# Attention activations taken two heads at a time, and LRU residual updates shared between VectorE and ScalarE with GpSimd

## The chip, the cores and the metric

The kernel runs on all 8 cores of one Trainium2 chip. Each core computes one of the 8 sequences of the batch; the cores exchange nothing. The time is that of the slowest core, in device microseconds (us), for one execution. Engines are named as in the profile: PE (TensorE), ACT (ScalarE), DVE (VectorE), POOL (GpSimd), SP (SyncE).

## What is computed

A trunk of two layers over x of 2048 tokens by 1024 channels. Each layer is: a half-step SwiGLU feed-forward (FFN, 2816 wide), a token mixer, another half-step FFN; each of the three is preceded by an RMSNorm with shift and scale from a conditioning vector, and its output is added to x through a gate. Layer 0 mixes with stick-breaking attention (16 heads of 64), layer 1 with a gated recurrence (RG-LRU, 1280 wide). The two mixers, cut to what matters:

```python
# layer 0: stick-breaking attention, per head, s < t
z = q @ k.T                                  # q scaled by 1/8
log_keep = where(mask, log_sigmoid(-z), 0)
later = reverse_cumsum(log_keep) - log_keep
w = where(mask, exp(log_sigmoid(z) + later), 0)
o = w @ v;  x = x + g * (o @ w_o)
# layer 1: RG-LRU
gate, xb = split(h @ w_in);  xc = causal_conv4(xb)
r, i = sigmoid(blockdiag(xc) ...)
a = exp(log_a(r));  b = sqrt(1 - a*a) * (i * xc)
hs[t] = a[t] * hs[t-1] + b[t]
x = x + g * ((gelu(gate) * hs) @ w_out)
```

## The kernel before

Everything is channels by tokens: `xT` (float32) and `hT` (bfloat16) hold 8 blocks of 128 channels by 2048 tokens in SBUF for the whole run. Weights stream through three slots (`w_get`), whose DMAs are issued on POOL's queue in the order of the program. A small dependency tracker (`Buf`, `Prog.op`) inserts waits: a reader waits for the last writer, a writer for the last writer and the readers. Only PE is excused from waiting for its own earlier instructions; ACT, DVE and POOL wait for their own results too. Each engine runs its instructions in program order.

**Attention (`attn_phase`).** Four head groups of four heads. A group first computes q, k and v (PE), then for each of four 512-token query chunks it walks the key blocks kb from the last (4*qc+3) down to 0, so 4, 8, 12 and 16 iterations, 40 in a group and 160 in all. The first three blocks of a chunk are on the diagonal and 128, 256 and 384 columns wide; all others are 512 wide (112 of the 160; the fourth block is 512 wide and also masked). Heads are numbered s_ = 0..3. One iteration does for each head: `zmm` (PE, z into bank s_%2, so heads 0 and 2 share bank 0 and heads 1 and 3 bank 1), `e_op` (ACT, e_sb = exp z; on diagonal blocks a DVE multiply by `tri`), `sp_op` (ACT, sp_sb = ln(1+e)), `r1_op` (PE, adds to the running sum in bank 2+s_), `E_op` (ACT, exp of that bank into E_sb), `w_op` (DVE, w_sb = e_sb*E_sb), `o_op` (PE, w times v into bank 6 or 7) and `r2_op` (PE, completes the running sum). Their order in the program (L694 to L724) is e0 e1, z2 z3, sp0 sp1, r1 of 0 and 1, e2 e3, then z0 and z1 of the next block, sp2 sp3, r1 of 2 and 3, E0..E3, w0..w3, then o0 o1 r2(0) r2(1) o2 o3 r2(2) r2(3). So on PE the matmuls z2 and z3 of a block stand behind all o and r2 of the block before.

**LRU (`lru_phase`).** Ten steps (two halves of 1024 tokens, five pairs of 128-channel blocks). The loop at L925 runs for step i: B1a (gate matmuls, ACT Square), A2a of i+1 (convolution on DVE), A1 of i+2 (input matmuls, ACT copies), B1b (gelu of i), A2b of i+1 (gate matmuls and sigmoids; ACT Exp; four POOL multiplies `ib*xc` and `ra*ra`; ACT Sqrt of `xc`), B2 (DVE `yT = ggB*hsB`), B3 (below), A2c (DVE `ib*xc`) and A3 (DVE scan) of i+1. B3 runs over 8 output blocks o and 2 token chunks tch: two matmuls into bank 6 or 7 in turn (tch 0 always in one bank, tch 1 in the other), then `resid_update`, one DVE instruction per tile, xT += bank * gate column. These are 16 tiles per step, 160 in all.

The helper `ACT` is L372, two-input DVE or POOL operations (`TT`) L375, `STT` L385, matmuls L360 and L363.

Of the kernel before, what the change touches and what calls it, by code (L numbers as in the profile page):

```python
# [4 lines left out]

F32 = mybir.dt.float32
# [239 lines left out]
def build(cfg, stages=None, final=True, plan=None):  # L246
# [340 lines left out]
    def attn_phase(l, j):  # L587
        sub = 1
        sub_norm(sub)
        with tl("qT", [128, 2, S], BF16) as qT, tl("kT", [128, 2, S], BF16) as kT, \  # L590
# [13 lines left out]
            for hg in range(D // 256):  # L604
# [36 lines left out]
                for qc in range(NT):  # L641
# [16 lines left out]

                    def e_op(s_, kb):
                        jd, cst = geom(kb)  # L660
                        zb = s_ % 2
                        ACT(e_sb[:, s_, cst:512], banks[zb][:, cst:512], AF.Exp, [bb[zb]], [eb[s_]])
                        if jd >= 0:
                            TT(dve, e_sb[:, s_, cst:cst + 128], e_sb[:, s_, cst:cst + 128], tri[:, :], ALU.mult,
                               [eb[s_], cb], [eb[s_]])

                    def sp_op(s_, kb):
                        jd, cst = geom(kb)
                        ACT(sp_sb[:, s_, cst:512], e_sb[:, s_, cst:512], AF.Ln, [eb[s_]], [spb[s_]], bias=1.0, scale=1.0)

# [66 lines left out]
    def lru_phase(l, j):  # L737
# [10 lines left out]
        NTH = TH // 512  # L748
        with tl("xbp0", [128, TH + 4], F32) as xbp0, tl("xbp1", [128, TH + 4], F32) as xbp1, \
                tl("xc0", [128, TH], F32) as xc0, tl("xc1", [128, TH], F32) as xc1, \  # L750
                tl("xcb0", [128, TH], BF16) as xcb0, tl("xcb1", [128, TH], BF16) as xcb1, \
                tl("ra0", [128, TH], F32) as ra0, tl("ra1", [128, TH], F32) as ra1, \
                tl("ib0", [128, TH], F32) as ib0, tl("ib1", [128, TH], F32) as ib1, \
                tl("yT", [128, 2, TH], BF16) as yT, tl("wri", [128, 2 * KR * 128], BF16) as wri, \
                tl("lt", [128, KR], F32) as lt, tl("halo", [128, KR, 4], F32) as halo, \
                tl("hlast", [128, KR], F32) as hlast, \
                tl("hsB0", [128, TH], F32) as hsB0, tl("hsB1", [128, TH], F32) as hsB1, \
                tl("ggB0", [128, TH], F32) as ggB0, tl("ggB1", [128, TH], F32) as ggB1:
# [143 lines left out]
            def B3(it):  # L902
# [160 lines left out]
```

How the kernel before makes its waits and increments, by code:

```python
                def body(h, e=e):  # L166
                    for r in e.recs:
                        if r.kind == "wait":
                            h.wait_ge(r.sem, r.val)
                        elif r.kind == "dma":
                            for ins in r.fn(h):
                                ins.then_inc(r.sem, 16)
                        else:
                            ins = r.fn(h)
                            if r.inc:
                                ins.then_inc(e.sem, 1)
```

## Time and profile before

| | us |
|---|---|
| median of 2 runs | 4582.42 (4573.88 and 4590.96) |
| the profiled execution, device time | 4590.47 |
| its span on the slowest core (core 7) | 4588.9 |
| spans of the 8 cores | 4542.0 to 4588.9 |
| PE busy | 3488.5 (76%) |
| DVE busy | 1776.6 (39%) |
| ACT busy | 1644.6 (36%) |
| POOL busy | 281.7 (6%) |

Busy times are sums over the whole span, in which FFN stages alternate with the mixers; they say nothing of which engine sets the time inside one stage. In a line of the timeline the first number is the start in us from the span's start, the second the length of the merged group, "x4" the number of instructions in it, and the bracket the idle time of that engine before it with what ended it. The mean time of an instruction counts from its start to its end; where consecutive instructions overlap, a group of four is shorter than four means. PEclk is the clock granted to TensorE as a share of 2.4 GHz.

### The profile page before, as it was taken

Reading aid. Unit: us, or ns where it says so; the run is one execution under the profiler, and the core shown is the slowest. Engines: PE = TensorE matmul, PEld = TensorE weight load, DVE = VectorE, ACT = ScalarE, POOL = GpSimd, SP = SyncE. Lnnn points to the kernel's source line nnn. Section 1 sums busy time; section 2 is a strip of 40 time slices with the busy share of each in tenths; the row PEclk is TensorE's granted clock in tenths of the full one; section 3 lists DMA queues with packets and bytes.
Section 4 is the critical chain, followed back from the end, with each engine's and each line's share of the span. In section 5 each row is a group of like instructions: output and inputs, shape, how many; then the busy total and the mean of one; then the engine's idle time right before and its main releaser. Section 6 shows DMA issues by size and latency. Waiting matters only on the chain.

```text
span 4588.9 us, 51284 instructions; the slowest of 8 cores (4542.0 to 4588.9 us)
## 1 busy us (share of the span) xinstructions
PE 3488.5 (76%) x14992; PEld 1361.4 (30%) x14992; DVE 1776.6 (39%) x2644; ACT 1644.6 (36%) x2980; POOL 281.7 (6%) x265
## 2 busy tenths in 40 slices
PE   3599976886887777687579995999926555399993
PEld 2244433112211311311134442444402111144442
DVE  1322343333334233333433224233347878523334
ACT  1301024772675378177430113200154444320012
POOL 0010000000000000000000000000002222000000
PEclk9999987668668778767889997999958777699996
DMA  7266321003100300400213222133202222213311
GB/s 145 33 80 82 45 29 19 1 1 46 19 1 5 60 1 1 65 1 1 37 14 42 28 35 35 19 50 42 25 9 37 32 28 28 28 19 51 42 15 73
DMA packets 219915, 152.18 MB, mean 33 GB/s; under 512 B 6656, under 2 KB 211968, under 8 KB 219648
## 3 DMA queue, kind: packets, MB, share of 16 engines
q0 software_dynamic: 214608, 131.84, 21.7%
q1 hardware_dynamic: 5040, 17.06, 1.1%
q8 instruction: 134, 2.20, 0.2%
q14 instruction: 133, 1.09, 0.1%
HBM read 272.32 MB, written 8.39 MB: 61 GB/s over the span
## 4 chain that ended last, share of the span: by engine, by line
PE 62%; DVE 14%; ACT 10%; issue 9%; DMA 4%; DVEq 1%; ACTq 0%; POOL 0%; SPq 0%; POOLq 0%
PE bank L363 51%; PE bank L360 10%; DVE xT L385 3%; DVE w_sb L375 3%; ACT sq L372 2%; ACT sp_sb L372 2%; ACT hT L372 2%; DMA wslot<-mod_w 2%; DVE inv L500 2%; DVE ntmp L385 2%; ACT E_sb L372 2%; DVE yT L375 1%; DVE hsB L858 1%; DMA wslot<-sb_w_qkv 1%; ACT e_sb L372 1%
## 5 line engine op out<-in xcount | busy, mean ns | idle before, releaser
L363 PE MATMUL bank<-hT,wslot 128*128 128x512 bf16 x6784 | 1512.6, 386 | 131.9 <-ACT xbp L372 81.5
L363 PEld LDWEIGHTS bank<-hT,wslot 128*128 128x128 bf16 x6784 | 671.9, 99 | 966.4 <-issue 196.7
L372 ACT ACTIVATE sg<-bank 128x512 f32<-128x512 f32 x352 | 209.7, 597 | 1443.4 <-PE bank L363 1443.3
L385 DVE SCALAR_TENSOR_TENSOR xT<-bank,gsc,xT 128x512 f32<-128x512 f32 x672 | 498.2, 750 | 379.3 <-PE bank L363 370.6
L375 DVE TENSOR_TENSOR actT<-bank,sg 128x512 bf16<-128x512 f32 x352 | 243.0, 691 | 979.1 <-PE bank L363 967.5
L363 PE MATMUL bank<-actT,wslot 128*128 128x512 bf16 x2816 | 610.4, 379 | 0.1
L375 DVE TENSOR_TENSOR w_sb<-e_sb,E_sb 128x512 bf16<-128x512 f32 (+3 forms) x640 | 349.8, 606 | 556.9 <-PE bank L360 483.9
L360 PE MATMUL bank<-sp_sb,cbf 128*128 128x512 bf16 (+3 forms) x1216 | 464.4, 453 | 60.8 <-ACT sp_sb L372 36.5
L372 ACT ACTIVATE e_sb<-bank 128x512 f32<-128x512 f32 (+3 forms) x640 | 310.8, 546 | 178.5 <-PE bank L363 178.2
L363 PEld LDWEIGHTS bank<-actT,wslot 128*128 128x128 bf16 x2816 | 274.3, 98 | 332.2 <-issue 28.6
L360 PE MATMUL bank<-w_sb,vv 128*64 128x512 bf16 (+3 forms) x640 | 249.0, 481 | 153.7 <-DVE w_sb L375 153.0
L363 PE MATMUL bank<-sq,cbf 128*128 128x512 bf16 x224 | 99.2, 622 | 334.4 <-ACT sq L372 333.9
L372 ACT ACTIVATE sp_sb<-e_sb 128x512 bf16<-128x512 f32 (+3 forms) x640 | 327.1, 560 | 59.6 <-PE bank L360 29.9
L372 ACT ACTIVATE E_sb<-bank 128x512 f32<-128x512 f32 (+3 forms) x640 | 289.4, 540 | 0.3 <-ACT E_sb L372 0.3
L363 PE MATMUL bank<-qT,kT 64*128 64x512 bf16 (+3 forms) x640 | 194.8, 439 | 39.4 <-ACT e_sb L372 28.3
L372 ACT ACTIVATE hT<-ntmp,modv 128x512 bf16<-128x512 f32 x192 | 138.6, 722 | 134.6 <-DVE ntmp L385 125.3
L372 ACT ACTIVATE sq<-xT 128x4096 bf16<-128x4096 f32 x28 | 100.9, 3604 | 233.9 <-DVE xT L385 106.9
L360 PEld LDWEIGHTS bank<-sp_sb,cbf 128*128 128x128 bf16 x1216 | 89.9, 103 | 300.8 <-issue 293.5
L363 PE MATMUL bank<-yT,wslot 128*128 128x512 bf16 x320 | 112.2, 454 | 82.6 <-DVE yT L375 53.0
L360 PEld LDWEIGHTS bank<-w_sb,vv 128*64 128x64 bf16 x640 | 64.9, 120 | 356.1 <-issue 354.1
L500 DVE RECIPROCAL inv<-inv 128x512 f32<-128x512 f32 x24 | 80.5, 3353 | 207.6 <-ACT inv L372 207.6
L385 DVE SCALAR_TENSOR_TENSOR ntmp<-xT,Asc,inv 128x512 f32<-128x512 f32 x192 | 141.9, 750 | 27.4 <-ACT hT L372 20.4
(79 smaller groups left out, 1656.0 us busy)
## 6 DMA issues: line engine op xcount, KB each, us to landing
wslot<-ffn_w_gu POOLq DMA_DIRECT2D x88, 512.0 KB, 7.8
wslot<-mod_w POOLq DMA_DIRECT2D x36, 1024.0 KB, 11.4
wslot<-ffn_w_down POOLq DMA_DIRECT2D x32, 512.0 KB, 5.9
wslot<-lru_w_in POOLq DMA_DIRECT2D x20, 512.0 KB, 5.8
xstage<-x SPq DMA_DIRECT2D x16, 512.0 KB, 3.8
out<-ost SPq DMA_DIRECT2D x16, 512.0 KB, 2.6
wslot<-ffn_w_down POOLq DMA_DIRECT2D x16, 384.0 KB, 5.1
wslot<-sb_w_qkv POOLq DMA_DIRECT2D x12, 512.0 KB, 12.9
```

The source lines that it names most:

```text
L360: OP(pe, lambda h: h.matmul(out, lhsT=lhsT, rhs=rhs, start=start, stop=stop, skip_group_check=True), reads, writes, eager=bool(stop))
L363: OP(pe, lambda h: h.matmul(out, lhsT=lhsT, rhs=rhs, start=start, stop=stop), reads, writes, eager=bool(stop))
L372: return OP(act, lambda h: h.activation(out=out, in_=in_, func=func, **kw), reads, writes)
L375: return OP(eng, lambda h: h.tensor_tensor(out=out, in0=in0, in1=in1, op=op), reads, writes)
L385: return OP(eng, lambda h: h.scalar_tensor_tensor(out=out, in0=in0, scalar=scalar, in1=in1, op0=op0, op1=op1), reads, writes)
L500: OP(dve, lambda h: h.reciprocal(out=inv[:], in_=inv[:]), [invb], [invb])
L858: OP(dve, (lambda h, c=c, n=n: h.tensor_tensor_scan(out=hsB[c][:, :], data0=ra[c][:, :], data1=ib[c][:, :], initial=hlast[:, n:n + 1], op0 ...
```

## The change

Three edits:

- The eight PSUM banks become slices of one tensor `psum_all` [128, 8, 512], at the same places.
- In attention, `e_op`, `sp_op`, `E_op` and `w_op` take a pair of heads (0,1 or 2,3) in one instruction of twice the columns: 12 ACT and 4 DVE instructions per iteration become 6 and 2. The mask multiply stays one per head. Each merged instruction waits for the buffers of both heads. Matmuls stay as they were, and so does their order on PE.
- In B3 of the LRU, the tiles with tch = 1 no longer go through `resid_update`: ACT multiplies the bank by the gate column into one of two new buffers `rtmp` (128x512, float32), and POOL adds that to `xT`. The allocations of `lru_phase` are rewritten with `ExitStack`, with the same tiles and the two new ones.

```diff
-    banks = [nc.alloc_psum_tensor(f"bank{i}", [128, 512], F32) for i in range(8)]
+    psum_all = nc.alloc_psum_tensor("psum_all", [128, 8, 512], F32)
+    banks = [psum_all[:, i, :] for i in range(8)]
...
-                    def e_op(s_, kb):
+                    def e_op(p_, kb):
                         jd, cst = geom(kb)
-                        zb = s_ % 2
-                        ACT(e_sb[:, s_, cst:512], banks[zb][:, cst:512], AF.Exp, [bb[zb]], [eb[s_]])
+                        s0 = 2 * p_
+                        ACT(e_sb[:, s0:s0 + 2, cst:512], psum_all[:, 0:2, cst:512], AF.Exp, [bb[0], bb[1]], [eb[s0], eb[s0 + 1]])
                         if jd >= 0:
-                            TT(dve, e_sb[:, s_, cst:cst + 128], e_sb[:, s_, cst:cst + 128], tri[:, :], ALU.mult,
-                               [eb[s_], cb], [eb[s_]])
+                            for s_ in (s0, s0 + 1):
+                                TT(dve, e_sb[:, s_, cst:cst + 128], e_sb[:, s_, cst:cst + 128], tri[:, :], ALU.mult,
+                                   [eb[s_], cb], [eb[s_]])
...
+                        ACT(sp_sb[:, s0:s0 + 2, cst:512], e_sb[:, s0:s0 + 2, cst:512], AF.Ln, [eb[s0], eb[s0 + 1]],
+                            [spb[s0], spb[s0 + 1]], bias=1.0, scale=1.0)
...
+                        ACT(E_sb[:, s0:s0 + 2, cst:512], psum_all[:, 2 + s0:4 + s0, cst:512], AF.Exp, [bb[2 + s0], bb[3 + s0]],
+                            [Eb[s0], Eb[s0 + 1]])
...
+                        TT(dve, w_sb[:, s0:s0 + 2, cst:512], e_sb[:, s0:s0 + 2, cst:512], E_sb[:, s0:s0 + 2, cst:512], ALU.mult,
+                           [eb[s0], eb[s0 + 1], Eb[s0], Eb[s0 + 1]], [wb_[s0], wb_[s0 + 1]])
...
                         e_op(0, kb)
-                        e_op(1, kb)
                         zmm(2, kb)
                         zmm(3, kb)
                         sp_op(0, kb)
-                        sp_op(1, kb)
                         r1_op(0, kb)
                         r1_op(1, kb)
-                        e_op(2, kb)
-                        e_op(3, kb)
+                        e_op(1, kb)
                         if not last:
                             zmm(0, kbs[ii + 1])
                             zmm(1, kbs[ii + 1])
-                        sp_op(2, kb)
-                        sp_op(3, kb)
+                        sp_op(1, kb)
                         r1_op(2, kb)
                         r1_op(3, kb)
-                        for s_ in range(4):
-                            E_op(s_, kb)
-                        for s_ in range(4):
-                            w_op(s_, kb)
+                        E_op(0, kb)
+                        E_op(1, kb)
+                        w_op(0, kb)
+                        w_op(1, kb)
...
-                        resid_update(bi, o, half * NTH + tch, sub)
+                        if (o * NTH + tch) % 2 == 0:
+                            resid_update(bi, o, half * NTH + tch, sub)
+                        else:
+                            ri = rot["nt"] % 2
+                            rot["nt"] += 1
+                            tcn = half * NTH + tch
+                            cs = slice(tcn * 512, (tcn + 1) * 512)
+                            lq = cur["l"] % 2
+                            ACT(rtmp[ri][:], banks[bi][:], AF.Identity, [bb[bi], modb[lq]], [rtb[ri]], bias=0.0,
+                                scale=gsc[lq][:, sub * KD + o: sub * KD + o + 1])
+                            TT(pool, xT[:, o, cs], xT[:, o, cs], rtmp[ri][:], ALU.add, [xb[tcn], rtb[ri]], [xb[tcn]])
```

## Rows read from the trace of the kernel before

**Rows 1.** The page: shares of the chain that ended last, by line
```profile
PE bank L363 51%; PE bank L360 10%; DVE xT L385 3%; DVE w_sb L375 3%; ACT sq L372 2%; ACT sp_sb L372 2%; ACT hT L372 2%; DMA wslot<-mod_w 2%; DVE inv L500 2%; DVE ntmp L385 2%; ACT E_sb L372 2%; DVE yT L375 1%; DVE hsB L858 1%; DMA wslot<-sb_w_qkv 1%; ACT e_sb L372 1%
```
**Rows 2.** Two attention loops, windows: length, busy PE, PEld, DVE, ACT, POOL, PEclk, DMA
```profile
1168.00:1455.00 287.00, 227.96 (x635) 51.97 (x634) 104.66 (x225) 220.32 (x478) 0.00 (x0) 0.68 0.02 4
1559.00:1838.00 279.00, 210.55 (x644) 52.61 (x644) 108.59 (x229) 220.59 (x478) 0.00 (x0) 0.78 0.02 4
```
**Rows 3.** Timeline of one 512-wide attention iteration at full granted clock
```profile
2169.69 2.06 ACT L372 ACTIVATE E_sb<-bank 128x512 f32<-128x512 f32 x4
2170.53 2.50 DVE L375 TENSOR_TENSOR w_sb<-e_sb,E_sb 128x512 bf16<-128x512 f32 x4 [4.38 <-PE bank L360]
2171.37 0.38 PE L360 MATMUL bank<-w_sb,vv 128*64 128x512 bf16 x1 [1.04 <-DVE w_sb L375]
...
2173.48 0.61 PE L360 MATMUL bank<-sp_sb,cbf 128*128 128x512 bf16 x2
2174.02 0.39 PE L363 MATMUL bank<-qT,kT 64*128 64x512 bf16 x2
...
2174.56 1.08 ACT L372 ACTIVATE e_sb<-bank 128x512 f32<-128x512 f32 x2 [0.64 <-PE bank L363]
...
2175.53 1.15 ACT L372 ACTIVATE sp_sb<-e_sb 128x512 bf16<-128x512 f32 x2
...
2176.57 1.57 ACT L372 ACTIVATE E_sb<-bank 128x512 f32<-128x512 f32 x3
```
**Rows 4.** Timeline of one such iteration at half the granted clock
```profile
1012.02 2.06 ACT L372 ACTIVATE E_sb<-bank 128x512 f32<-128x512 f32 x4
...
1015.79 0.64 PE L360 MATMUL bank<-w_sb,vv 128*64 128x512 bf16 x2
1016.36 1.03 PE L360 MATMUL bank<-sp_sb,cbf 128*128 128x512 bf16 x2
1017.33 0.61 PE L363 MATMUL bank<-qT,kT 64*128 64x512 bf16 x2
...
1018.09 1.08 ACT L372 ACTIVATE e_sb<-bank 128x512 f32<-128x512 f32 x2 [1.40 <-PE bank L363]
...
1020.10 1.09 ACT L372 ACTIVATE E_sb<-bank 128x512 f32<-128x512 f32 x2
```
**Rows 5.** Lines by form: busy us, mean ns of one, idle before
```profile
L372 ACT ACTIVATE E_sb<-bank 128x512 f32<-128x512 f32 x448 | 230.4, 610 | 0.0
L372 ACT ACTIVATE xc<-xc 128x1024 f32<-128x1024 f32 x20 | 20.0, 1048 | 0.1
L375 DVE TENSOR_TENSOR ib<-ib,xc 128x1024 f32<-128x1024 f32 x20 | 23.5, 1218 | 15.5 <-ACT xc L372 15.5
```
**Rows 6.** Timeline, ACT: an activation and the next, which reads its result
```profile
3407.72 0.21 ACT L372 ACTIVATE lt<-sm 128x10 f32<-128x10 f32 x1
3408.03 0.21 ACT L372 ACTIVATE lt<-lt 128x10 f32<-128x10 f32 x1
```
**Rows 7.** Timeline of one B3 of the LRU, ACT and DVE
```profile
3688.49 1.60 DVE L385 SCALAR_TENSOR_TENSOR xT<-bank,gsc,xT 128x512 f32<-128x512 f32 x2 [1.27 <-PE bank L363]
...
3690.35 2.00 ACT L372 ACTIVATE xc<-xc 128x1024 f32<-128x1024 f32 x2
...
3694.33 1.41 DVE L385 SCALAR_TENSOR_TENSOR xT<-bank,gsc,xT 128x512 f32<-128x512 f32 x2 [0.26 <-PE bank L363]
...
3700.99 1.41 DVE L385 SCALAR_TENSOR_TENSOR xT<-bank,gsc,xT 128x512 f32<-128x512 f32 x2 [0.26 <-PE bank L363]
3702.32 2.35 DVE L375 TENSOR_TENSOR ib<-ib,xc 128x1024 f32<-128x1024 f32 x2
```
**Rows 8.** Timeline of the same LRU step: DVE beside POOL
```profile
3680.25 6.98 DVE L375 TENSOR_TENSOR yT<-ggB,hsB 128x512 bf16<-128x512 f32 x4
...
3684.28 2.40 POOL L375 TENSOR_TENSOR ib<-ib,xc 128x1024 f32<-128x1024 f32 x1 [0.35 <-ACT ib L372]
3686.73 4.09 POOL L375 TENSOR_TENSOR xc<-ra 128x1024 f32<-128x1024 f32 x2
```

More of the change, by code:

```diff
@@ L4 @@
 from concourse.bass_utils import run_bass_kernel_spmd
+from contextlib import ExitStack
 F32 = mybir.dt.float32
@@ L657, in zmm, with sp_op @@
                            True, True, [kb_, qb_], [bb[zb]])
-                    def e_op(s_, kb):
+                    def e_op(p_, kb):
                         jd, cst = geom(kb)
-                        zb = s_ % 2
-                        ACT(e_sb[:, s_, cst:512], banks[zb][:, cst:512], AF.Exp, [bb[zb]], [eb[s_]])
+                        s0 = 2 * p_
+                        ACT(e_sb[:, s0:s0 + 2, cst:512], psum_all[:, 0:2, cst:512], AF.Exp, [bb[0], bb[1]], [eb[s0], eb[s0 + 1]])
                         if jd >= 0:
-                            TT(dve, e_sb[:, s_, cst:cst + 128], e_sb[:, s_, cst:cst + 128], tri[:, :], ALU.mult,
-                               [eb[s_], cb], [eb[s_]])
-                    def sp_op(s_, kb):
+                            for s_ in (s0, s0 + 1):
+                                TT(dve, e_sb[:, s_, cst:cst + 128], e_sb[:, s_, cst:cst + 128], tri[:, :], ALU.mult,
+                                   [eb[s_], cb], [eb[s_]])
+                    def sp_op(p_, kb):
                         jd, cst = geom(kb)
-                        ACT(sp_sb[:, s_, cst:512], e_sb[:, s_, cst:512], AF.Ln, [eb[s_]], [spb[s_]], bias=1.0, scale=1.0)
+                        s0 = 2 * p_
+                        ACT(sp_sb[:, s0:s0 + 2, cst:512], e_sb[:, s0:s0 + 2, cst:512], AF.Ln, [eb[s0], eb[s0 + 1]],
+                            [spb[s0], spb[s0 + 1]], bias=1.0, scale=1.0)
                     def r1_op(s_, kb):
@@ L673, in r1_op, with E_op, w_op @@
                         MM(banks[2 + s_][:, cst:512], negUI, sp_sb[:, s_, cst:512], False, True, [cb, spb[s_]], [bb[2 + s_]], skip=True)
-                    def E_op(s_, kb):
+                    def E_op(p_, kb):
                         jd, cst = geom(kb)
-                        ACT(E_sb[:, s_, cst:512], banks[2 + s_][:, cst:512], AF.Exp, [bb[2 + s_]], [Eb[s_]])
-                    def w_op(s_, kb):
+                        s0 = 2 * p_
+                        ACT(E_sb[:, s0:s0 + 2, cst:512], psum_all[:, 2 + s0:4 + s0, cst:512], AF.Exp, [bb[2 + s0], bb[3 + s0]],
+                            [Eb[s0], Eb[s0 + 1]])
+                    def w_op(p_, kb):
                         jd, cst = geom(kb)
-                        TT(dve, w_sb[:, s_, cst:512], e_sb[:, s_, cst:512], E_sb[:, s_, cst:512], ALU.mult,
-                           [eb[s_], Eb[s_]], [wb_[s_]])
+                        s0 = 2 * p_
+                        TT(dve, w_sb[:, s0:s0 + 2, cst:512], e_sb[:, s0:s0 + 2, cst:512], E_sb[:, s0:s0 + 2, cst:512], ALU.mult,
+                           [eb[s0], eb[s0 + 1], Eb[s0], Eb[s0 + 1]], [wb_[s0], wb_[s0 + 1]])
                     def o_op(s_, kb):
@@ L748, in lru_phase, with al @@
         NTH = TH // 512
[L749 to L758, printed above, removed]
+        with ExitStack() as es:
+            def al(name, shape, dt):
+                return es.enter_context(tl(name, shape, dt))
+            xbp0, xbp1 = al("xbp0", [128, TH + 4], F32), al("xbp1", [128, TH + 4], F32)
+            xc0, xc1 = al("xc0", [128, TH], F32), al("xc1", [128, TH], F32)
+            xcb0, xcb1 = al("xcb0", [128, TH], BF16), al("xcb1", [128, TH], BF16)
+            ra0, ra1 = al("ra0", [128, TH], F32), al("ra1", [128, TH], F32)
+            ib0, ib1 = al("ib0", [128, TH], F32), al("ib1", [128, TH], F32)
+            yT = al("yT", [128, 2, TH], BF16)
+            wri = al("wri", [128, 2 * KR * 128], BF16)
+            lt = al("lt", [128, KR], F32)
+            halo = al("halo", [128, KR, 4], F32)
+            hlast = al("hlast", [128, KR], F32)
+            hsB0, hsB1 = al("hsB0", [128, TH], F32), al("hsB1", [128, TH], F32)
+            ggB0, ggB1 = al("ggB0", [128, TH], F32), al("ggB1", [128, TH], F32)
+            rt0, rt1 = al("rt0", [128, 512], F32), al("rt1", [128, 512], F32)
             hsB = [hsB0, hsB1]
             ggB = [ggB0, ggB1]
+            rtmp = [rt0, rt1]
+            rtb = [Buf("rt0"), Buf("rt1")]
             Bh = [Buf("hsB0"), Buf("hsB1")]
```

## The prediction

> **What bounds the kernel now.** I read the page's chain of work first. PE matmuls at L363 hold half of it and those at L360, which belong to the attention loop alone, another tenth; ACT and DVE lines of the attention and the LRU have 1 to 3% each [rows 1]. So neither edited stage is bound by one engine over its length, and the answer has to come from the order of events inside one iteration. The windows say the same: in an attention loop of 287 us PE is busy for 228 and ACT for 220, at a granted clock of 0.68 [rows 2].
>
> Next the timeline of one 512-wide iteration. From E0 at 2169.69 to the next E0 at 2176.57 is a period of 6.88 us [rows 3]. The links of the loop are to be seen in it: E0 to w0 takes 0.84 (E0 lasts 0.61, DVE starts 0.23 later), w0 to o0 0.84 (0.69 and 0.15), then PE works through o0, o1, r2, o2, o3, r2 until z2 and z3 start at 2174.02, e2 starts 0.54 later, sp2 at 2175.53 and the next E0 at 2176.57. ACT sat idle for 0.64 in front of e2, waiting for z2: ACT is nearly full, but the loop that closes through PE and DVE sets the period. At half the clock the same loop takes 8.08 (1012.02 to 1020.10), with 1.40 of ACT idle before e2 [rows 4]. In both cases the interval is latency, an engine waiting for a result, and not a lack of throughput.
>
> The second thing to see is how ACT's instructions overlap. One 512-wide exp has a mean of 0.610 us [rows 5], but four in a row take 2.06 [rows 3], so each starts 0.483 after the one before. A 1024-wide activation lasts 1.048 [rows 5] and two of them in a row take 2.00 [rows 7], a spacing of 0.95. Two narrow ones cost 0.966, a wide one 0.95: when instructions are back to back the fixed part is already hidden, and the merge frees 0.02 us of ACT for each pair, not 0.17 (2 x 0.610 - 1.05) as the means suggest.
>
> **Attention: what the merge costs.** I rebuild the loop from E(0,1) at time 0 with these durations, at full clock. E(0,1) lasts 1.06 (0.610 and half of 512 more columns at the difference of the rows, 0.45). DVE starts 0.23 later, at 1.29 instead of 0.84. w(0,1) lasts 1.22, the 1024-wide row of DVE [rows 5], so o0 starts at 1.29 + 1.22 + 0.15 = 2.66 instead of 1.68. E(2,3) starts at 0.95 and ends at 2.01; w(2,3) can follow w(0,1) at a spacing of about 1.13 (two take 2.35 [rows 7]), from 2.42 to 3.64, so o2 and o3 start at 3.79, instead of o2 at 2172.82 - 2169.69, about 3.1. From here PE has the pair o2, o3 (about 0.3, half of the 0.57 that it takes at half clock, 1015.79 to 1016.36 [rows 4]), r2 of 2 and 3 (0.54, from 2173.48 to 2174.02 [rows 3]): z2 and z3 start at 4.64, against 4.33. e(2,3) starts 0.54 later, at 5.18. Before, sp2 could start 0.97 after e2, while e3 was still running; now sp(2,3) needs the whole e(2,3): 1.06 and the gap between an activation and the one that reads it, 0.10 (3407.93 to 3408.03 [rows 6]). So sp(2,3) starts at 6.34, and E(0,1) one spacing of about 1.0 later: 7.35. I take 7.4, against 6.88: **+0.5 us**. The same at half clock: o0 at 2.66, then o0 and o1 0.57, r2 0.97 (1016.36 to 1017.33 [rows 4]), o2 and o3 0.57, r2 0.97, hence z2 at 5.74; 0.76 to e (1017.33 to 1018.09 [rows 4]), 1.16, and 1.0 give 8.66 against 8.08: +0.58. So the price hardly depends on the clock.
>
> Other links checked for a stall of their own. e(0,1) of the next block waits for w(0,1), which reads the same e_sb: 2.51 and some 0.15, then its sp ends before 5, while e(2,3) is not ready until 5.18. r1 of 2 and 3 waits for the whole sp(2,3) and ends near 8.3, when E(2,3) would start at 7.4 + 0.95 = 8.35. Both are just covered; if they were not, 0.1 to 0.3 more would show.
>
> The narrow blocks (48 iterations of 128 to 384 columns) pay the same two exposed waits with shorter instructions, and the mask multiplies of both heads now come between e and sp. No row gives this directly; the bounds are nothing and the 0.5 of a wide block, and I take 0.4. Sum: 112 x 0.53 (between the two) + 48 x 0.4 = 59 + 19 = 78 us. Bounds: 0.3 per iteration if the waits release sooner (48 us), 0.8 if the two covered links show (128 us).
>
> A rule of the Trainium skill speaks against this estimate. "ScalarE: Activation LUTs", section "What ACT_TABLE_LOAD costs", gives an activation with immediate operands 186 ns plus 0.833 ns per column and an overlap of about 93 ns between neighbours. By it a merge would free 93 ns, six merges 0.56 us per iteration. The trace does not agree: its spacing of 0.483 for 512 columns leaves 0.02 [rows 3, 5, 7].
>
> **LRU: what the split costs.** B3 before: pairs of tiles finish every 1.66 us (3694.33 to 3700.99 is four periods), of which DVE works 1.41 and idles 0.26 for PE [rows 7]. That is one bank's loop: matmuls into bank 6, DVE, matmuls again. Giving bank 7 to ACT and POOL doesn't shorten bank 6's loop, so the steady state stays at 1.66: gain nothing. POOL's add should take half of a 1024-wide product, so between 1.0 (`xc<-ra`, two in 4.09) and 1.2 (`ib`, 2.40) [rows 8], and ACT's 0.7: both fit under 1.66, which is their cover.
>
> The head of B3 gets worse. ACT has the two Sqrt of the next step in front, until 3692.35 [rows 7]. The first ACT tile so ends near 3693.0, and only then may PE refill bank 7. DVE used to start its fourth pair at 3694.33; now its third starts there, so the last of 8 starts one period later, at 3702.6, and DVE is free at 3703.35 instead of 3702.3 to 3702.4, where ib*xc follows without a gap [rows 7]: +0.95. PE is also slower at the head of B3: its first pair reaches DVE spread over 1.60, the later ones over 1.41 [rows 7], and the second of a pair of matmuls at half clock comes about 0.4 late (twice 0.2). With the new wait it may stay slow for a pair or two more: I take 0.4, bounds 0 to 1.7. What is queued on ACT behind the new activations is the hlast copy and the next Square, on POOL the weight DMA for a later B3; both have slack.
>
> The tail gets worse too. During POOL's two `ib` multiplies DVE's 0.69 us yT products stretched: four took 6.98 us, while DVE's bank-fed updates beside `xc<-ra` (until 3690.82) took 1.60 a pair [rows 7, 8]. So a DVE product of two SBUF inputs waits for POOL, one with a PSUM input doesn't. The last POOL add (about 3703.9 to 3705) now meets ib*xc: one of DVE's two waits for up to its length, 1.0 to 1.2. I take 1.0, bounds 0 and 2.5. DVE is the path here (ib, scan, the next convolution follow without idle), so nine steps pay 0.95 + 0.4 + 1.0 = 2.35 us, and the tenth, with no Sqrt in front, under 1: **+22 us**, bounds 8 and 45.
>
> The Trainium skill, "SBUF — State Buffer", section "Who interferes with whom", says the same in sharper form: whichever of the two starts first keeps the shared ports for its whole instruction. The trace agrees, with 6.98 us for four products; by that rule, if DVE's first product starts before POOL's last add, only the second one waits.
>
> **Sum.** 78 + 22 = +100 us. On the profiled execution (4590.5, span 4588.9) that is 4690; the median of the runs is 8 lower, so I predict **4682**. The psum_all edit moves nothing and costs nothing: same banks, same engines.
>
> **Rivals.**
>
> A, faster: the fixed cost of an activation is really saved, and ACT is the pacing engine. Then an iteration loses 6 x 0.16 = 0.96 us, as by the means of rows 5, and 160 of them 154 us; with the LRU's +22 that is 4450. For it: ACT is busy 220 of 287 us [rows 2]. Against: the measured spacing and the 0.64 of idle before e2 [rows 3]. It decides only if the period falls below 6.88. By the skill's figure (0.56 an iteration) it would be 4515.
>
> B, hidden: the longer chain is absorbed, the period stays within 0.1, and only the LRU pays: 4582 + 16 + 22 = 4620. For it: w(0,1) is one instruction and o0, o1 run together. Against: E to w and e to sp are both dependent and both 0.45 longer.
>
> C, the clock: the loops have clocks of 0.68 and 0.78 [rows 2], a mean of 0.73 between levels of 0.5 and 1, so some 46% of the wide iterations are fast. PE is now denser in waits. If all were slow: 112 x 0.46 x 1.2 = 62 more, 4744. All fast: 73 less, 4609.
>
> D: POOL's adds prove slower than 1.66 (they too lose the ports at times) and pace B3: at 2.5 a pair, 8 x 0.84 x 10 = 67 more, 4750.
>
> **Numbers.** My forecast (+56 to +164 with the clock mix unchanged) has 0.70, A 0.07, B 0.09, C towards slow 0.08 and D 0.06. The own range of the forecast is 4640 to 4745; with B and C at the edges 4620 to 4755 holds eight in ten. The measurement tells about 2%, 92 us, from no change: the limit is 4674, just under my number. Of the forecast's 0.70 about 0.42 lies above it and 0.28 below. Slower: 0.42 + 0.08 + 0.06 = 0.56; within: 0.28 + 0.09 = 0.37; faster: 0.07.
>
> **What would show it.** In the profile after: E_sb<-bank 128x1024 instructions of about 1.05 us, and periods of 7.4 (full clock) and 8.6 (half), with sp starting some 1.15 after e in each pair; if periods are at or below 6.9, the attention step is wrong. ACT's busy sum in the loops falls by only about the difference of the means, while its idle before sp grows. In B3: DVE's updates single, 1.66 apart, the first gap near 3 us; POOL adds of 1.0 to 1.2 us; one of the two ib*xc products over 2 us; LRU steps of 53 instead of 51 us. An ACT activation of 1024 columns from two banks that takes other than 1.05, or a clock that settles at one level through all four loops, would break the sum.

## The result and the profile after

The changed kernel takes 4788.77 us (median of 11 runs, lowest 4784.19); the kernel before, run beside it, 4593.51 (10 runs). The ratio is 1.0443, 95% interval 1.0414 to 1.0472: slower by 4.4%, some 200 us, where +100 was forecast. The profiled execution took 4787.44 us, with a span of 4785.6 on its slowest core against 4588.9: +196.7.

The page of the changed kernel, busy times and the granted clock in 40 slices:

```profile
PE 3430.0 (72%) x14992; PEld 1326.0 (28%) x14992; DVE 1716.7 (36%) x2244; ACT 1663.8 (35%) x2100; POOL 387.9 (8%) x345
PEclk6799977567657755775669998899967777689996
```

ACT has 880 instructions fewer, and its busy sum is 19 us larger: the new `rt` activations of the LRU are 55 us of it, so the rest fell by only 36 us, with 960 fewer instructions in the attention. The windows of two attention loops of the changed kernel (length, busy PE, PEld, DVE, ACT, POOL, PEclk, DMA share, GB/s), to be held against [rows 2]:

```profile
1245.00:1520.00 275.00, 175.57 (x538) 35.76 (x538) 83.95 (x109) 185.32 (x202) 0.00 (x0) 0.62 0.00 1
1675.00:1950.00 275.00, 179.13 (x534) 35.52 (x533) 83.49 (x106) 184.97 (x201) 0.00 (x0) 0.60 0.00 1
```

The clock is 0.62 and 0.60 where it was 0.68 and 0.78. One wide iteration of the changed kernel, in its timeline, answers to [rows 3, 4]:

```profile
1007.81 1.01 ACT L374 ACTIVATE E_sb<-psum_all 128x1024 f32<-128x1024 f32 x1
1009.12 2.59 DVE L377 TENSOR_TENSOR w_sb<-e_sb,E_sb 128x1024 bf16<-128x1024 f32 x2 [6.29 <-PE psum_all L362]
1009.16 1.02 ACT L374 ACTIVATE E_sb<-psum_all 128x1024 f32<-128x1024 f32 x1 [0.34 <-PE psum_all L362]
1010.44 1.02 ACT L374 ACTIVATE e_sb<-psum_all 128x1024 f32<-128x1024 f32 x1 [0.26 <-DVE w_sb L377]
1010.50 0.64 PE L362 MATMUL psum_all<-w_sb,vv 128*64 128x512 bf16 x2 [1.44 <-DVE w_sb L377]
1011.07 1.03 PE L362 MATMUL psum_all<-sp_sb,cbf 128*128 128x512 bf16 x2
1012.60 1.03 PE L362 MATMUL psum_all<-sp_sb,cbf 128*128 128x512 bf16 x2
1013.57 0.61 PE L365 MATMUL psum_all<-qT,kT 64*128 64x512 bf16 x2
1014.38 1.02 ACT L374 ACTIVATE e_sb<-psum_all 128x1024 f32<-128x1024 f32 x1 [1.12 <-PE psum_all L365]
1015.49 1.06 ACT L374 ACTIVATE sp_sb<-e_sb 128x1024 bf16<-128x1024 f32 x1
1016.46 1.95 ACT L374 ACTIVATE E_sb<-psum_all 128x1024 f32<-128x1024 f32 x2
```

The period is 8.65 (1007.81 to 1016.46), where the prediction had 8.66 for half clock; sp follows e by 1.11. None of the 96 plain wide iterations (512 columns, no mask) is shorter than 7.6 us, on any of the eight cores. On the slowest core of the kernel before 36 were, on the others 37 to 56; below, an iteration under 7.6 us is called fast. In both kernels none of the 16 masked wide iterations ran at full clock: before they took 7.11 us or more, where 6.13 is reached with fillers (e4 below), and after 8.05 or more. The spacing of the `E_sb` starts over all 160 iterations, from the timelines of the slowest core of each, tells where the attention stage's time went:

| iterations | count | before, mean us | after, mean us | difference in all |
|---|---|---|---|---|
| wide, no mask | 96 | 7.56 | 8.62 | +101.6 |
| wide, mask | 16 | 7.13 | 8.14 | +16.1 |
| 384 columns | 16 | 5.69 | 6.51 | +13.1 |
| 256 columns | 16 | 4.22 | 4.81 | +9.5 |
| 128 columns, first of a chunk | 12 | 9.34 | 10.45 | +13.4 |
| across two head groups | 3 | 110.6 | 112.6 | +5.8 |

First to last, the 160 iterations took 1442.7 us and now take 1602.1: +159.4. From the LRU's scan of the first of its ten steps to that of the last, nine steps on, it took 464.1 (3443.34 to 3907.45) and now 499.0 (3605.09 to 4104.04): +34.9. Together +194, of the span's +197. No other stage moved by more than 2 us. Groups of the changed kernel by form, as in [rows 5]:

```profile
L374 ACT ACTIVATE E_sb<-psum_all 128x1024 f32<-128x1024 f32 x224 | 222.6, 1016 | 16.8 <-PE psum_all L362 16.7
L377 DVE TENSOR_TENSOR w_sb<-e_sb,E_sb 128x1024 bf16<-128x1024 f32 x224 | 268.6, 1223 | 636.1 <-ACT E_sb L374 385.8 <-PE psum_all L362 242.4 <-DVE w_sb L377 3.5
L377 POOL TENSOR_TENSOR xT<-xT,rt 128x512 f32<-128x512 f32 x80 | 106.4, 1330 | 63.9 <-ACT rt L374 63.9
L377 DVE TENSOR_TENSOR ib<-ib,xc 128x1024 f32<-128x1024 f32 x20 | 37.1, 1895 | 15.5 <-ACT xc L374 15.5
```

Chips differ, and in some executions the cores of one die ran at a lower clock; all comparisons below are of undisturbed runs with the kernel before on the same chip, and where there was none (e4) the cores of the undisturbed die are read.

### The profile page after: what moved, and what is told of

Same layout as the page of the kernel before. It is cut to its first block, busy times and chain, and to the rows that moved or that the text cites. A ratio compares the mean times of both kernels' runs of the same rounds, so it can differ in the third digit from the quotient of the medians.

```text
span 4785.6 us, 47705 instructions; the slowest of 8 cores (4760.3 to 4785.6 us)
## 1 busy us (share of the span) xinstructions
PE 3430.0 (72%) x14992; PEld 1326.0 (28%) x14992; DVE 1716.7 (36%) x2244; ACT 1663.8 (35%) x2100; POOL 387.9 (8%) x345
## 4 chain that ended last, share of the span: by engine, by line
PE 60%; ACT 14%; DVE 12%; issue 8%; DMA 4%; POOL 1%; DVEq 0%; ACTq 0%; SPq 0%; POOLq 0%
PE psum_all L365 49%; PE psum_all L362 10%; DVE w_sb L377 4%; ACT e_sb L374 3%; ACT sq L374 2%; DMA wslot<-mod_w 2%; ACT sp_sb L374 2%; ACT hT L374 2%; DVE inv L502 2%; ACT E_sb L374 2%; DVE xT L387 2%; DVE ntmp L387 2%; DMA wslot<-sb_w_qkv 1%; DVE hsB L870 1%; ACT L374 1%
## 5 line engine op out<-in xcount | busy, mean ns | idle before, releaser
L365 PE MATMUL psum_all<-hT,wslot 128*128 128x512 bf16 x6784 | 1512.6, 386 | 139.1 <-ACT xbp L374 86.9
L365 PEld LDWEIGHTS psum_all<-hT,wslot 128*128 128x128 bf16 x6784 | 672.2, 99 | 973.5 <-issue 204.3
L362 PE MATMUL psum_all<-sp_sb,cbf 128*128 128x512 bf16 (+3 forms) x1216 | 495.4, 506 | 164.8 <-ACT sp_sb L374 164.6
L365 PE MATMUL psum_all<-actT,wslot 128*128 128x512 bf16 x2816 | 610.4, 379 | 0.1
L387 DVE SCALAR_TENSOR_TENSOR xT<-psum_all,gsc,xT 128x512 f32<-128x512 f32 x592 | 441.4, 751 | 453.6 <-PE psum_all L365 448.5
L377 DVE TENSOR_TENSOR w_sb<-e_sb,E_sb 128x1024 bf16<-128x1024 f32 (+3 forms) x320 | 334.9, 1064 | 718.0 <-ACT E_sb L374 413.8
L365 PEld LDWEIGHTS psum_all<-actT,wslot 128*128 128x128 bf16 x2816 | 274.4, 98 | 332.2 <-issue 28.5
L374 ACT ACTIVATE e_sb<-psum_all 128x1024 f32<-128x1024 f32 (+3 forms) x320 | 286.4, 895 | 215.3 <-PE psum_all L365 164.1
L374 ACT ACTIVATE sp_sb<-e_sb 128x1024 bf16<-128x1024 f32 (+3 forms) x320 | 297.1, 928 | 173.4 <-PE psum_all L362 106.3
L374 ACT ACTIVATE E_sb<-psum_all 128x1024 f32<-128x1024 f32 (+3 forms) x320 | 279.2, 888 | 35.0 <-PE psum_all L362 34.7
```

What stands on the lines that cost most here:

```text
L362: OP(pe, lambda h: h.matmul(out, lhsT=lhsT, rhs=rhs, start=start, stop=stop, skip_group_check=True), reads, writes, eager=bool(stop))
L365: OP(pe, lambda h: h.matmul(out, lhsT=lhsT, rhs=rhs, start=start, stop=stop), reads, writes, eager=bool(stop))
L374: return OP(act, lambda h: h.activation(out=out, in_=in_, func=func, **kw), reads, writes)
L377: return OP(eng, lambda h: h.tensor_tensor(out=out, in0=in0, in1=in1, op=op), reads, writes)
L387: return OP(eng, lambda h: h.scalar_tensor_tensor(out=out, in0=in0, scalar=scalar, in1=in1, op0=op0, op1=op1), reads, writes)
```

## The experiments

Three theories were put to the test. T1: the merge makes the loop of one iteration longer by the predicted half microsecond. T2: the longer wait of PE also takes away the full clock that 4 of 10 wide iterations had. T3: the LRU loses at the head of B3, where PE waits for ACT, and at its tail, where DVE's `ib` products meet POOL's adds. The rivals: the two edits act on each other (R1); the wide instructions themselves lower the clock (R2); the clock has nothing to do with PE's idle time. The edits are shown as they work out; in the kernels that were run, settings at the top choose between these forms.

**e1_attn_only.** The attention merge, and B3 as before:

```diff
-                        if (o * NTH + tch) % 2 == 0:
+                        if True:
                             resid_update(bi, o, half * NTH + tch, sub)
```

> The attention merge alone, the LRU as before. Theory T1 (latency plus clock): the merge brings nearly the whole of the attention stage's +160 us between the two traces, since the two stages share nothing; 4592 + 160 = 4750 us, wide iterations of 8.65 us at half clock and none near 7.4. Rival R1 (the two edits interact, the clock of attention falling because of something in the changed program as a whole): clearly less, 4680 us or under, with fast iterations back.

Measured 4744 us (4742 to 4745), ratio 1.0333 (1.0309 to 1.0356); no plain wide iteration is fast, and the loops are 1600.2 us long in all. The attention edit alone brings the attention stage's whole loss. R1 falls.

**e2_lru_only.** The LRU split alone; all attention operations one head at a time.

> The LRU split alone, attention as before. T1: +35 us (4627), steps of 54.7 to 55.5 us instead of 51.1 to 51.6. My prediction had +22, so 4614. Rival: the split is free and the LRU's extra time in the trace after comes from the attention stage's clock; then within 5 us of before.

Measured 4622.6 us, ratio 1.0076 (1.005 to 1.0102), scans 499.0 us first to last: +34.9, as in the full change. The two edits add up. In this run 48 of the 96 plain wide iterations were fast on the slowest core. The attention is that of the kernel before here and in e10 and e11; over all cores of these three and of the kernel before, 35 to 60 were fast. The time follows: in the kernel before, the core with 56 ended at 4542 us and the one with 36 at 4589.

**e3_change_fill.** The changed kernel with filler matmuls in PE's waits:

```diff
+                    def filler(n):
+                        for _ in range(n):
+                            MM(banks[7][:, :], zeros_bf[:, :], hT[:, 0, 0:512], False, True, [cb, hb[0]], [bb[7]], skip=True)
...
                             zmm(1, kbs[ii + 1])
+                        filler(1)
                         sp_op(1, kb)
                         r1_op(2, kb)
                         r1_op(3, kb)
+                        filler(3)
                         E_op(0, kb)
```

> The changed kernel with filler matmuls on PE in the attention loop: per iteration three matmuls of zeros (512 columns, added to bank 7, so they change no result) between r1 of heads 2, 3 and the first o, where PE idled 1.4 to 1.9 us, and one before r1 of heads 2, 3, where it idled 0.5 to 0.8. Theory T2 (the missing fast iterations are the clock, and the clock fell because PE is idle for longer): the granted clock in the loops rises from 0.58 towards 1, wide iterations fall from 8.65 to about 7.4, and the time to about 4789 - 112 x 1.2 = 4655 us. Rival (the clock is set by something else, such as the whole chip's load or the place in the run): no fast iterations, and the fillers cost from 0 to 0.4 us each iteration, 4789 to 4850 us.

Measured 4673.1 us in one run, against 4586 to 4594 of the kernel before: 80 of 96 plain wide iterations fast on the slowest core, 80 to 87 over all. Its timeline, ACT and PE of one iteration:

```profile
1002.88 1.95 ACT L378 ACTIVATE E_sb<-psum_all 128x1024 f32<-128x1024 f32 x2
1005.57 0.41 PE L366 MATMUL psum_all<-w_sb,vv 128*64 128x512 bf16 x2 [1.21 <-DVE w_sb L381]
1007.58 0.39 PE L369 MATMUL psum_all<-qT,kT 64*128 64x512 bf16 x2
1008.17 1.02 ACT L378 ACTIVATE e_sb<-psum_all 128x1024 f32<-128x1024 f32 x1 [0.38 <-PE psum_all L369]
1009.29 1.06 ACT L378 ACTIVATE sp_sb<-e_sb 128x1024 bf16<-128x1024 f32 x1
1010.25 1.95 ACT L378 ACTIVATE E_sb<-psum_all 128x1024 f32<-128x1024 f32 x2
```

The period at full clock is 7.37. The prediction's reconstruction gave 7.35: o0 at 2.66 (here 2.69), z2 at 4.64 (4.70), e at 5.18 (5.29), sp at 6.34 (6.41). So T1 holds at both clocks, and T2 holds here: useless work in the waits brings the clock back, and the changed kernel is some 116 us faster with it than without (4673 and 4789, on different chips), though PE does more.

**e4_before_fill.** The kernel before with two fillers in front of o0 and one at the other place.

> The kernel before with fillers of the same kind, two between r1 and o (idle 1.04 us) and one before r1 of heads 2, 3. T2: the slow share of the wide iterations (8.08 us) turns fast (6.88), all 112 of them: before minus 0.62 x 112 = 70 us, 4522 us, and faster than either kernel. Rival: the clock does not follow, and the time is as before or up to 40 us more for the fillers.

In four of its six runs the four cores of one die ended at 4463 to 4489 us, in the other two no core ended below 4572. The cores of the kernel before end at 4534 to 4592, and 4522 was expected. All 96 plain wide iterations were fast on all eight cores of the profiled run, with a mean of 6.89 on the four that ended early.

**e5_merge_e_sp** and **e6_merge_E_w.** Half of the merge each, LRU as before: in e5 only `e_op` and `sp_op` take a pair, in e6 only `E_op` and `w_op`. The diff of e5 against the changed kernel:

```diff
                     def E_op(p_, kb):
-                        ACT(E_sb[:, s0:s0 + 2, cst:512], psum_all[:, 2 + s0:4 + s0, cst:512], AF.Exp, ...)
+                        for s_ in (s0, s0 + 1):
+                            ACT(E_sb[:, s_, cst:512], banks[2 + s_][:, cst:512], AF.Exp, [bb[2 + s_]], [Eb[s_]])
...
                     def w_op(p_, kb):
-                        TT(dve, w_sb[:, s0:s0 + 2, cst:512], ...)
+                        for s_ in (s0, s0 + 1):
+                            TT(dve, w_sb[:, s_, cst:512], e_sb[:, s_, cst:512], E_sb[:, s_, cst:512], ALU.mult, ...)
```

> Only e_op and sp_op take two heads at once; E_op, w_op and the LRU as before. T1 (each merge adds the latency that its reader can no longer hide): sp(2,3) waits for the whole e(2,3), which adds 1.16 - 0.97 = 0.2 us: wide iterations of 8.25 at half clock and 7.05 at full. Rival (the whole price sits here, since ACT's own results are read by ACT): 8.65 and 7.4.

> Only E_op and w_op take two heads at once; the rest as before. T1: o0 starts 0.98 us later, of which the two o that now run together give back 0.57 at half clock: 8.08 + 0.41 = 8.49; at full clock 7.19. With e5 this adds up to the 0.57 of the full merge at half clock. Rival (the pairing of o pays for all of it): 8.1 and 6.9.

Timelines of ACT, first e5, then e6, from one E to the next:

```profile
1406.47 2.04 ACT L378 ACTIVATE E_sb<-psum_all 128x512 f32<-128x512 f32 x4
1412.63 1.02 ACT L378 ACTIVATE e_sb<-psum_all 128x1024 f32<-128x1024 f32 x1 [1.18 <-PE psum_all L369]
1414.71 2.04 ACT L378 ACTIVATE E_sb<-psum_all 128x512 f32<-128x512 f32 x4
```

```profile
1402.00 1.94 ACT L378 ACTIVATE E_sb<-psum_all 128x1024 f32<-128x1024 f32 x2
1408.53 1.09 ACT L378 ACTIVATE e_sb<-psum_all 128x512 f32<-128x512 f32 x2 [1.40 <-PE psum_all L369]
1410.54 1.94 ACT L378 ACTIVATE E_sb<-psum_all 128x1024 f32<-128x1024 f32 x2
```

The periods are 8.24 and 8.54, and so are the medians over the 96: +0.16 and +0.46 on 8.08, against the expected 0.17 and 0.41; together 0.62, where the full merge has 0.57. Neither has a fast iteration on its slowest core (on the others e5 has one at most), and so both cost more than their latency: 4685.7 us, ratio 1.0224 (1.018 to 1.0268), and 4703.0 in one run against 4581 to 4585. In the masked and narrow iterations the shares turn round: with 256 columns e5 adds 0.59 to the 4.22, all that the full merge adds, and e6 0.12; with 512 and mask e5 adds 0.59 and e6 0.39. So it is the pair of e and sp that makes those blocks dear.

**e7_merge_wide.** The merge only where the block is 512 wide:

```diff
+                    def mrg(kb):
+                        return geom(kb)[0] <= 0
```

> All four merges, but on the 512-wide blocks alone; the 48 narrow diagonal blocks of 128 to 384 columns one head at a time as before, the LRU as before. The traces give the narrow blocks 36 us of the attention stage's 159 (13 for 384 columns, 10 for 256, 13 for the first of a chunk). T1: E_sb starts of these blocks return to 4.2, 5.7 and 9.4 us spacing and the time is 4744 - 36 = 4708 us. My prediction priced the narrow blocks at 19 us: 4725. Rival: with narrow blocks less idle, the clock comes back in the wide ones, under 4690.

Measured 4708 us, ratio 1.0273 (1.0228 to 1.0317). The 384- and 256-column iterations are back at 5.72 and 4.16; the first of a chunk, whose spacing starts in the wide iteration before it, is at 9.98, only half way back to 9.34. All loops together take 1567.8 us, 32 less than in e1. No fast iteration came back.

**e8_before_delay512** and **e9_before_delay128.** No merge at all: the kernel before with one more ACT instruction in the loop, of 512 or 128 columns.

```diff
+                        ACT(ntmp[0][:, 0:512], ntmp[1][:, 0:512], AF.Copy, [ntmpb[1]], [ntmpb[0]])
                         E_op(0, kb)
```

> The kernel before with one added ACT copy of 512 columns, between buffers that nothing reads, in front of E0 of each iteration: no merge, only 0.48 us more latency in the loop. T2 (any latency in the loop that leaves PE idle longer takes the fast iterations away): all wide iterations at half clock, 8.56 us, and 4592 + 112 x (0.48 + 0.5) + 48 x 0.48 = 4725 us. Rival R2 (the merged instructions themselves cause the low clock): the mix of fast and slow stays, 8.56 and 7.36, 4592 + 77 = 4669 us.

> The kernel before with an added ACT copy of 128 columns in front of E0, about 0.2 us of latency. T2 in a graded form: if the fast share falls with the idle of PE step by step, it lies between the kernel before (36 of 96 plain wide iterations under 7.6) and the longer delay (none); 8.28 and 7.08 us. At 4592 + 160 x 0.2 = 4624 if the mix stays, 4680 if no fast iteration is left.

The timeline of ACT in e8:

```profile
1015.97 0.63 ACT L378 ACTIVATE ntmp<-ntmp 128x512 f32<-128x512 f32 x1
1016.49 2.06 ACT L378 ACTIVATE E_sb<-psum_all 128x512 f32<-128x512 f32 x4
1024.57 0.63 ACT L378 ACTIVATE ntmp<-ntmp 128x512 f32<-128x512 f32 x1
1025.09 2.06 ACT L378 ACTIVATE E_sb<-psum_all 128x512 f32<-128x512 f32 x4
```

The period is 8.60; 1 of 96 plain wide iterations is fast, and 0 to 3 on the other cores; 4714 us, ratio 1.0286 (1.0242 to 1.033). The copy holds E0 back by 0.52 us (1015.97 to 1016.49), which is 83 us over 160 iterations, and cost 131. R2 falls: with every attention instruction one head wide, a delay alone takes the full clock away. The short delay left 17 of 96, 14 to 20 over all cores (4640.7 us, one run, against 4590 and 4604).

**e12_before_fill1** and **e13_before_fill2.** The kernel before with one or two fillers in front of o0.

> The kernel before with a single filler matmul of zeros for each attention iteration, in front of o0, where PE idles for 1.04 us. Three fillers made all wide iterations fast (6.88) and brought the undisturbed cores to 4465 to 4489 us. T2: one is enough to keep part or all of them fast, 4500 to 4560 us, with less of TensorE's work added. Rival: the clock needs more than this, 4590.

> The kernel before with two filler matmuls of zeros per attention iteration in front of o0 (the three-filler kernel without the one before r1 of heads 2 and 3). T2: the fast share of the 96 plain wide iterations lies above the 69 of one filler, 85 or more, and an undisturbed run takes 4480 to 4540 us. Rival: it was the filler at the second place that lifted the clock; share and time stay as with one, 4583.

With one: 69 of 96 fast on the slowest core, 69 to 77 over all, and 4582.6 and 4583.1 us against 4589.8 and 4603.8. The iterations gained on every core, yet the time hardly moved and missed the 4500 to 4560 that was expected: on cores 4 to 7 the stretch from the last E to the first scan, which the edit doesn't touch, took 1249 to 1251 us where the other four, as in the kernel before, needed 1221 to 1224, at a granted clock of 0.88 for 0.90. Cores 0 to 3 ended at 4521 to 4547, cores 4 to 7 at 4562 to 4581. Why that stretch was longer is not known; cores 0 and 1 of e11, which has no filler, took 1248 and 1249 us for it as well. With two: 91 of 96, and 4503.9 and 4504.4 us against 4578.4, 4582.7, 4584.3 and 4600.6 (median 4583.5): 79 us or 1.7% less than the kernel before, with all eight cores of the profiled run between 4470 and 4503, and the fastest whole runs of this study. The share rose with no filler at the second place, so the rival of this run falls. Windows of two attention loops in it (columns as above):

```profile
1168.00:1455.00 287.00, 209.60 (x838) 58.54 (x838) 118.24 (x231) 203.20 (x434) 4.36 (x5) 0.90 0.07 10
1559.00:1838.00 279.00, 198.54 (x837) 57.87 (x838) 108.93 (x202) 184.40 (x386) 5.94 (x7) 0.91 0.13 20
```

The share of fast iterations rises with each filler and falls with each delay, so the rival that the clock has nothing to do with PE's waits falls too. The series in order of what was done to them (for e3, e5, e6 and the change the fast iteration is itself longer):

| kernel | fast of 96, slowest core | over all eight cores | mean us, slowest core |
|---|---|---|---|
| before, with 3 fillers (e4) | 96 | 96 | 6.92 |
| before, 2 fillers (e13) | 91 | 91 to 94 | 6.94 |
| before, 1 filler (e12) | 69 | 69 to 77 | 7.19 |
| before | 36 | 36 to 56 | 7.56 |
| before, 0.2 us delay (e9) | 17 | 14 to 20 | 7.95 |
| before, 0.5 us delay (e8) | 1 | 0 to 3 | 8.51 |
| e and sp merged (e5) | 0 | 0 to 1 | 8.18 |
| E and w merged (e6) | 0 | 0 | 8.49 |
| changed | 0 | 0 | 8.62 |
| changed, 4 fillers (e3) | 80 | 80 to 87 | 7.49 |

**e10_split_2to7** and **e11_split_2to6.** Attention as before, and the LRU's split for part of the output blocks:

```diff
-                        if (o * NTH + tch) % 2 == 0:
+                        if not (tch == 1 and 2 <= o <= 7):
```

> Attention as before. The LRU's split only for output blocks 2 to 7, so that the first four tiles of B3 go through DVE while ACT still has its two Sqrt: the wait of PE for ACT at the head should go, the POOL add beside ib*xc at the tail stays. T3 (head 1.8 us, tail 1.7 us of the 3.6 us that a step lost): steps of 51.2 + 1.7 = 52.9 us, 4592 + 17 = 4609 us. Rival (the split costs in its steady state): steps stay near 54.8.

> As the last, but the split ends at output block 6, so that the last tile goes through DVE and the last POOL add is over before ib*xc. T3: steps of 51.2 us as before, 4592 us within 8. Rival 1 (the steady state gains once head and tail are gone): steps of 50 or less. Rival 2 (the tail's loss is not POOL's hold of the ports): 52.9 as in the run before.

First to last scan takes 470.9 us in e10 and 468.1 in e11, against 464.1 before and 499.0 with the full split. Removing the head took 28 of the 35 us away, more than the 18 expected; the seven middle steps of e10 are 51.9 to 52.8, those of the kernel before 51.1 to 52.8. The reason that so little is left is in the timeline of e10, first below; that of the changed kernel follows it:

```profile
3685.35 1.87 PE L369 MATMUL psum_all<-yT,wslot 128*128 128x512 bf16 x4 [4.16 <-DVE yT L381]
3699.21 3.51 DVE L381 TENSOR_TENSOR ib<-ib,xc 128x1024 f32<-128x1024 f32 x2
3699.83 1.81 POOL L381 TENSOR_TENSOR xT<-xT,rt 128x512 f32<-128x512 f32 x1 [0.40 <-ACT rt L378]
3702.64 2.34 DVE L904 TENSOR_TENSOR_SCAN hsB<-ra,hlast,ib 128x1024 f32<-128x1024 f32 x1
```

```profile
3865.98 1.87 PE L365 MATMUL psum_all<-yT,wslot 128*128 128x512 bf16 x4 [4.14 <-DVE yT L377]
3867.10 0.75 DVE L387 SCALAR_TENSOR_TENSOR xT<-psum_all,gsc,xT 128x512 f32<-128x512 f32 x1 [1.27 <-PE psum_all L365]
3868.96 2.00 ACT L374 ACTIVATE xc<-xc 128x1024 f32<-128x1024 f32 x2
3869.18 0.75 DVE L387 SCALAR_TENSOR_TENSOR xT<-psum_all,gsc,xT 128x512 f32<-128x512 f32 x1 [1.33 <-PE psum_all L365]
3870.87 0.67 ACT L374 ACTIVATE rt<-psum_all,gsc 128x512 f32<-128x512 f32 x1
3871.68 3.53 PE L365 MATMUL psum_all<-yT,wslot 128*128 128x512 bf16 x8 [2.67 <-ACT rt L374]
3873.72 0.75 DVE L387 SCALAR_TENSOR_TENSOR xT<-psum_all,gsc,xT 128x512 f32<-128x512 f32 x1 [3.79 <-PE psum_all L365]
...
3882.05 0.75 DVE L387 SCALAR_TENSOR_TENSOR xT<-psum_all,gsc,xT 128x512 f32<-128x512 f32 x1 [0.92 <-PE psum_all L365]
3882.20 1.27 POOL L377 TENSOR_TENSOR xT<-xT,rt 128x512 f32<-128x512 f32 x1 [0.36 <-ACT rt L374]
...
3882.72 4.04 DVE L377 TENSOR_TENSOR ib<-ib,xc 128x1024 f32<-128x1024 f32 x2
...
3883.83 1.84 POOL L377 TENSOR_TENSOR xT<-xT,rt 128x512 f32<-128x512 f32 x1 [0.36 <-ACT rt L374]
...
3886.68 2.34 DVE L870 TENSOR_TENSOR_SCAN hsB<-ra,hlast,ib 128x1024 f32<-128x1024 f32 x1
```

Counted from the first matmul of B3, the ib products start at 14.95 before (3702.32, and the matmul at 3687.37), 16.74 in the change and 13.86 in e10; the scan starts at 17.22, 20.70 and 17.29. So the split does free DVE 1.1 us earlier once its head is right, and POOL's hold on the products (3.51 instead of 2.35) takes it back. In e11, where the last tile is DVE's again, the products take 2.35 and start at 15.24, and the scan starts at 17.51. Neither gains: 4592.4 and 4594.5 us in one run each, against 4589.8 and 4603.8. T3's places were right: without the head's wait the products start earlier, and without the last POOL add they take 2.35 again. Its shares (1.8 and 1.7 us a step) left out that the tail is paid by the DVE time which the split frees.

## Why the prediction was wrong

The direction and the latency mechanism were right. The size was half of what came, outside the range of 4620 to 4755, because the forecast held the clock fixed and priced three waits too low. Term by term, in us:

| term | predicted | measured |
|---|---|---|
| 96 plain wide iterations, at a fixed mix of clocks | 51 (96 x 0.53) | 51.8 |
| the same, by the change of mix | 0 (in rival C) | 49.8 |
| 16 masked wide iterations | 8 (16 x 0.53) | 16.1 |
| narrow iterations (44 of the 48 have a row in the table) | 19 | 36.0 |
| across head groups | 0 | 5.8 |
| LRU | 22 | 34.9 |
| sum | 100 | 194.4 |

The upper bounds of the two parts, 128 and 45, add up to 173 and not to the 164 of the stated forecast; even 173 falls short.

**What bounds the kernel**: right. The loop through PE and DVE set the period, and what the merge saved on ACT goes by the spacing and not the means: a pair of merged exps takes 1.95 us in the change, a spacing of 0.93, and four single ones 2.04 to 2.06. The 93 ns which a merge would save by the figures of the Trainium skill ("ScalarE: Activation LUTs", section "What ACT_TABLE_LOAD costs") are 0.03 to 0.04 us here.

**The wide loop, +0.5 to +0.58**: right. Half clock 8.65 for a predicted 8.66, full clock 7.37 for 7.35 (e3), and the halves 0.16 and 0.46 for 0.17 and 0.41 (e5, e6). In the means of the table it is 8.62 - 8.08 = 0.54, over 96 iterations 52 us.

**The clock, "the price hardly depends on the clock"**: this is the step that failed. The price at each clock was right, but the forecast was made "with the clock mix unchanged", and the change itself moved the mix: from 36 fast iterations of 96 to none. Rival C, all slow, was priced at 62 us (from a fast share of 46% read off two windows, where this core had 38% of the plain wide iterations and no masked one). It had 8% of the chances and stood apart from the forecast. It belonged inside: the forecast itself said that PE would wait half a microsecond longer in each iteration. Measured, the loss of the fast iterations is (8.08 - 7.56) x 96 = 50 us in the profiled pair. e8 shows it without any merge, e3 and e13 show the way back. At 4682 + 62 = 4744 rival C would still have been 45 short, which is the terms below.

**The narrow blocks, 0.4 each, 19 us in 48**: mis-sized. The three narrow kinds take 36 us more in the table, 0.6 to 1.1 each, and the 16 masked wide ones +1.0 each, though I had counted them as plain. The term "the mask multiplies of both heads now come between e and sp" was named and then not priced. The timelines show it in one 256-column iteration, before and after:

```profile
1256.44 0.66 ACT L372 ACTIVATE e_sb<-bank 128x256 f32<-128x256 f32 x2 [0.20 <-PE bank L363]
1256.93 0.57 DVE L375 TENSOR_TENSOR e_sb<-e_sb,tri 128x128 f32<-128x128 f32 x2 [1.28 <-ACT e_sb L372]
1257.32 0.72 ACT L372 ACTIVATE sp_sb<-e_sb 128x256 bf16<-128x256 f32 x2 [0.21 <-DVE e_sb L375]
```

```profile
1304.97 0.60 ACT L374 ACTIVATE e_sb<-psum_all 128x512 f32<-128x512 f32 x1
1305.67 0.49 DVE L377 TENSOR_TENSOR e_sb<-e_sb,tri 128x128 f32<-128x128 f32 x2 [1.47 <-ACT e_sb L374]
1306.26 0.63 ACT L374 ACTIVATE sp_sb<-e_sb 128x512 bf16<-128x512 f32 x1 [0.69 <-DVE e_sb L377]
```

Before, sp started 0.88 after e, while the second head's mask product still ran; now it starts 1.29 after, when the wider exp and both mask products are over. The upper bound of 0.5 was taken from a loop without a mask, and so was no bound. Two runs bear on it: in e5 the e and sp pair alone adds 0.59 to a 256-column block, and in e7 leaving the narrow blocks alone returns 32 us. The clock has no part in this loss as far as it shows: none of the masked wide iterations was at full clock before either. No run took the mask products away by themselves.

**The LRU, +22**: 34.9 measured, within its bounds of 8 and 45. Head: PE waits for ACT's first `rt` until 3871.68, 5.70 after the first matmul of B3; the prediction had it near 3693.0, which is 5.6 after. Then the matmuls were at half clock for a pair or two more, and the ib products start 1.79 late for an assumed 1.35. Tail: 1.69 for an assumed 1.0 (4.04 against 2.35): DVE's first product came behind one POOL add and the second behind another, so both waited (the prediction had one waiting). The Trainium skill, "SBUF — State Buffer", section "Who interferes with whom", has whichever starts first keep the ports. The trace agrees: the products stretch to 4.04, and the second add to 1.84 from 1.27. The sum is 3.5 us a step for 2.35; over nine steps that is 31 of the 35 us, and the rest was not traced. The steady state of 1.66 was right: 3873.72 to 3882.05 is five periods of 1.67.

**Rivals A, B and D** all fall: no 512-wide period fell under 8.0 in the change, the chain was not absorbed, and POOL's adds of 1.33 fit under 1.66.

What stays open: which property of PE's activity the clock follows. Fillers and delays were both put in places where PE waits, and change its work and its idle time together. Why the fast share of one kernel differs between cores (36 to 56 of 96 before) is not explained either.

## What to carry to other kernels

Two instructions merged into one save what their spacing exceeds the wide one's by, which can be nothing, and cost their readers the wait for the second half; look at the group length in the timeline before counting means. Where TensorE shows two clock levels in the rows of one loop, a longer wait in the loop can cost the fast level too, so the new period is to be multiplied with a new mix of clocks, and an existing wait may be worth filling: two matmuls of zeros per iteration made this kernel 1.7% faster. Work moved to a second engine helps only if that engine is free when the first tile comes, and, as here, a GpSimd instruction costs VectorE time when VectorE reads two SBUF operands meanwhile (3.51 to 4.04 us for two products instead of 2.35) and not when one comes from PSUM (0.75 for an update beside a POOL add as without one).

## What was unexpected of the hardware

Useless matmuls made the kernel faster: 320 of them took it from about 4583 to 4504 us, with the granted clock of an attention loop at 0.90 and 0.91, where the kernel before had 0.68 and 0.78. And a copy that held the loop back by 0.52 us, once per iteration, cost 131 us where the delays alone add up to 83.
